# Every norm's inverse root made by ScalarE alone as exp(-ln(mean + eps) / 2)

**Profile.** The page is one execution under the profiler, slowest core; times in us unless marked ns, Lnnn a source line. Parts: engine busy times, 40 slices in busy tenths (PEclk is TensorE's granted clock), DMA queues, the critical chain, the costliest instruction groups (busy, mean ns, idle before and its releaser), DMA issues.

```text
span 2800.7 us, 42757 instructions
## 1 busy us (share of the span) xinstructions
PE 2587.7 (92%) x17783; PEld 2337.7 (83%) x17783; DVE 1771.7 (63%) x2827; ACT 1316.6 (47%) x2335; POOL 193.3 (7%) x223
## 2 busy tenths in 40 slices
PE   3699999999998999999999999999889899997887
PEld 2689898999987888888888879998459599995587
DVE  6967667777867765676566578854334556653254
ACT  2245556554445554555455454444334375443243
POOL 0011111100001000000000020000200200001101
PEclk7899999999999999999999989999779899997688
DMA  9966565679875876886666524455005145551032
GB/s 319 386 191 209 187 198 190 210 257 299 292 229 145 245 213 192 229 231 182 194 186 192 170 95 151 151 174 165 0 20 162 60 151 171 176 177 49 1 121 76
DMA packets 506592, 493.16 MB, mean 176 GB/s; under 512 B 15063, under 2 KB 480366, under 8 KB 506126
## 3 DMA queue, kind: packets, MB, share of 16 engines
q1 hardware_dynamic: 506398, 490.42, 56.1%
HBM read 488.28 MB, written 2.10 MB: 175 GB/s over the span
## 4 chain that ended last, share of the span: by engine, by line
PE 81%; DVE 10%; ACT 4%; DMA 2%; issue 2%; POOL 1%; SPq 0%; DVEq 0%; ACTq 0%
PE bank L457 17%; PE bank L440 14%; PE bank L442 14%; PE bank L441 14%; PE bank L459 9%; DVE acc L1504 2%; PE bank L944 2%; DMA araw<-in_w_ada_dram 2%; PE bank L863 2%; DVE wl L1474 1%; POOL X L2153 1%; ACT wh L994 1%; PE bank L830 1%; DVE t L1840 1%; PE bank L853 1%
## 5 line engine op out<-in xcount | busy, mean ns | idle before, releaser
L1474 DVE TENSOR_TENSOR wl<-wraw,wh 128x512 fp32r<-128x512 f32 x1464 | 1015.0, 701 | 766.7 <-ACT wh L994 764.8
L994 ACT ACTIVATE wh<-wraw 128x512 fp32r<-128x512 f32 x1464 | 914.7, 630 | 1110.2 <-PE bank L442 701.2
L440 PE MATMUL bank<-ah,wh 128*128 128x272 f32 (+1 forms) x3488 | 1021.4, 293 | 40.2 <-DVE wl L1474 15.4
L442 PE MATMUL bank<-ah,wl 128*128 128x272 f32 (+1 forms) x3488 | 1005.1, 288 | 0.0
L441 PE MATMUL bank<-al,wh 128*128 128x272 f32 (+1 forms) x3488 | 1000.6, 287 | 0.0
L440 PEld LDWEIGHTS bank<-ah,wh 128*128 128x128 f32 x3488 | 666.4, 191 | 51.3 <-issue 19.2
L441 PEld LDWEIGHTS bank<-al,wh 128*128 128x128 f32 x3488 | 665.6, 191 | 2.7 <-issue 1.2
L442 PEld LDWEIGHTS bank<-ah,wl 128*128 128x128 f32 x3488 | 665.6, 191 | 0.0
L457 PE MATMUL bank<-pair,wh 128*128 128x512 f32 x1408 | 493.0, 394 | 7.9 <-DVE pair L1578 4.8
L459 PE MATMUL bank<-pair,wl 128*128 128x256 f32 x1408 | 395.7, 281 | 0.0
L457 PEld LDWEIGHTS bank<-pair,wh 128*128 128x128 f32 x1408 | 265.5, 189 | 67.4 <-DVE pair L1578 8.6
(11 more groups left out here) (318 smaller groups left out, 2224.4 us busy)
## 6 DMA issues: line engine op xcount, KB each, us to landing
araw<-in_w_ada_dram SPq DMA_DIRECT2D x192, 512.0 KB, 5.1
wraw<-in_w_ffn_in_dram SPq DMA_DIRECT2D x176, 512.0 KB, 5.3
wraw<-in_w_in_dram SPq DMA_DIRECT2D x74, 1024.0 KB, 6.0
wraw<-in_attn_w_in_dram SPq DMA_DIRECT2D x48, 1024.0 KB, 5.1
wraw<-in_gla_w_in_dram SPq DMA_DIRECT2D x48, 1024.0 KB, 5.3
wraw<-in_w_ffn_out_dram SPq DMA_DIRECT2D x40, 1024.0 KB, 5.3
wraw<-in_w_out_dram SPq DMA_DIRECT2D x16, 1024.0 KB, 7.4
wraw<-in_attn_w_out_dram SPq DMA_DIRECT2D x16, 1024.0 KB, 5.3
```

Of the source, the lines that this page charges most:

```text
L440: pe.e.matmul(out(j), wh, ah(kt), start=first(j, i), stop=False, skip_group_check=True)
L442: m = pe.e.matmul(out(j), wl, ah(kt), start=False, stop=last(j, i), skip_group_check=True)
L994: act.e.activation(k.wh[:, s % RING, :], src, ACT.Copy).then_inc(k["high_made"], 1)
L1474: dve.e.tensor_tensor(k.wl[:, r, :], src, k.wh[:, r, :].bitcast(F32), ALU.subtract).then_inc(k["low_made"], 1)
```

**Starting point.**

- Median of three runs (lowest, highest): 2801.2 us (2788.94, 2806.71)
- The profiled execution: its time, its span: 2801.98 us, 2800.7 us
- Busy: TensorE, VectorE, ScalarE, GpSimd: 92%, 63%, 47%, 7% of the span
- Chain that ended last: TensorE, VectorE, ScalarE: 81%, 10%, 4%
- Reciprocals at line 1526, 8 of 128x256 or 128x272: median 1752 ns
- Reciprocal at line 1526, 1 of 128x1088: 6953 ns
- Reciprocals at line 1929, 24 of 128x272: median 1844 ns
- Sqrt at line 1016, 8; at line 1303, 24: median 474 ns; 470 ns
- Mean granted TensorE clock: 0.936

**Reference program.**

```python
def rmsnorm_2(x, w):
    xf = x.astype(jnp.float32)
    y = xf * lax.rsqrt(jnp.mean(xf * xf, axis=-1, keepdims=True) + NORM_EPS)
    return (y * w.astype(jnp.float32)).astype(x.dtype)
...
    q = apply_axial_rope(rmsnorm_2(q, q_norm), ang_row, ang_col)
    k = apply_axial_rope(rmsnorm_2(k, k_norm), ang_row, ang_col)
...
        h = h + rmsnorm_2(y, post_norm[i])
```

**Patch.** Each Sqrt of ScalarE becomes two activations, Ln(mean + eps) and then Exp(-0.5 times that), the second behind the first through a semaphore. VectorE's reciprocals of the roots are left out; VectorE waits for ScalarE's result instead. The recurrence's multiplication with the root moves from place 75 to place 71 in the order of work beside the weight splits.

```diff
+def act_inverse_root(k, dst, sums, n):
+
+    act = k.act
+    act.after(act.step(act.e.activation(dst, sums, ACT.Ln, bias=k.col[:, 0:1], scale=1.0 / n)))
+    return act.e.activation(dst, dst, ACT.Exp, scale=-0.5)
+
+
 def act_root(k, dst, n):
 
-    k.act.e.activation(dst[:, 0:n], k.b(6, n), ACT.Sqrt, bias=k.col[:, 0:1], scale=1.0 / D).then_inc(k["root_made"], 1)
+    act_inverse_root(k, dst[:, 0:n], k.b(6, n), D).then_inc(k["root_made"], 1)
...
     act.e.activation(k.qk[:, 0, :], q, ACT.Square).then_inc(k["oh_squared"], 1)
     yield at + 68
     act.wait_ge(k["oh_summed"], hf + 1)
-    act.e.activation(k.qk[:, 1, :], k.bank[:, 2:4, :].rearrange("p a b -> p (a b)"), ACT.Sqrt, bias=k.col[:, 0:1],
-                     scale=1.0 / P).then_inc(k["oh_root_made"], 1)
+    act_inverse_root(k, k.qk[:, 1, :], k.bank[:, 2:4, :].rearrange("p a b -> p (a b)"), P).then_inc(k["oh_root_made"], 1)
...
         act.wait_ge(k["heads_summed"], i + 1)
         if i >= 2:
             act.wait_ge(k["head_made"], i - 1)
-        act.e.activation(k.rsh[:, i % 2, :], k.b(4 + i % 2), ACT.Sqrt, bias=k.col[:, 0:1],
-                         scale=1.0 / P).then_inc(k["head_root_made"], 1)
+        act_inverse_root(k, k.rsh[:, i % 2, :], k.b(4 + i % 2), P).then_inc(k["head_root_made"], 1)
...
     act.wait_ge(k["head_sums_made"], 4)
     sums = proj[:, 0:8:2, :]
-    act.e.activation(sums, sums, ACT.Sqrt, bias=k.col[:, 0:1], scale=1.0 / 512).then_inc(k["head_sums_made"], 1)
+    act_inverse_root(k, sums, sums, 512).then_inc(k["head_sums_made"], 1)
...
-def dve_reciprocal(k, ap, sem, value):
-    dve = k.dve
-    dve.wait_ge(sem, value)
-    dve.after(dve.step(dve.e.reciprocal(ap, ap)))
...
-    dve_reciprocal(k, k.rs[:, 0:S], k["root_made"], 1)
+    dve.wait_ge(k["root_made"], 1)
...
     rs = k.qk[:, 1, :]
-    for h in range(4):
-        yield at + 70 + h
-        dve.wait_ge(k["oh_root_made"], hf + 1)
-        m = dve.step(dve.e.reciprocal(rs[:, h * S:(h + 1) * S], rs[:, h * S:(h + 1) * S]))
-    yield at + 75
-    dve.after(m)
+    yield at + 71
+    dve.wait_ge(k["oh_root_made"], hf + 1)
     dve.e.tensor_tensor(q, q, rs, ALU.mult).then_inc(k["oh_normed"], 1)
...
-    dve_reciprocal(k, k.rs[:, 0:n], k["root_made"], root)
+    dve.wait_ge(k["root_made"], root)
...
     if stage is not None:
-        dve_reciprocal(k, k.rs2[:, 0:m_n], k["root_made"], root + 1)
+        dve.wait_ge(k["root_made"], root + 1)
...
     def turn_end(i):
         r, s = k.rt[:, i % 2, :], k.rsh[:, i % 2, :]
         dve.wait_ge(k["head_root_made"], i + 1)
-        rooted = dve.step(dve.e.reciprocal(s, s))
         dve.wait_ge(k["head_sined"], i + 1)
         dve.wait_ge(k["head_cosed"], i + 1)
         dve.e.tensor_tensor(r, r, k.t4[:, i % 4, :], ALU.add).then_inc(k["head_crossed"], 1)
         dve.wait_ge(k["head_crossed"], i + 1)
-        dve.after(rooted)
         dve.e.tensor_tensor(k.proj2[:, i, :], r, s, ALU.mult).then_inc(k["head_made"], 1)
...
-    dve_reciprocal(k, proj[:, 0:8:2, :], k["head_sums_made"], 5)
+    dve.wait_ge(k["head_sums_made"], 5)
```

**Effect.** Change in run time: +0.92%.

The changed kernel takes 2823.32 us (median of six runs, 2818.27 to 2829.11); the kernel before takes 2798.55 us in six runs on the same chips (2788.94 to 2806.71). The ratio is 1.0092, with a 95% interval of 1.0074 to 1.011: the change costs some 25 us. The profiled execution is the quickest of the six, 2818.27 us with a span of 2817.0 us, so the two traces stand only 16.3 us apart.

The account below looks back on a forecast made before the run. The prediction took the loop of ScalarE and VectorE to set the pace in the head groups, 15.6 us against TensorE's 14.0: +15 us there and -3.7 us elsewhere, about +11 us, 2813 us, range 2796 to 2832.

Parts of the forecast that it names:

- Two loads per root: Head norms of the attention input projection: Ln and Exp each load a table of 1.28 us, root 0.47 to about 3.5 us.
- The length of the ring: Head groups of the attention input projection: the loop of ScalarE and VectorE sets the pace, 15.6 us against 14.0.
- ScalarE's idle 4.15 us in a group before: Attention input projection, kernel before: ScalarE idle 4.15 us at one place per group, because VectorE's reciprocals hold up the eviction.
- Ten groups, less a lead of 1 us: Attention input projection: ten groups lose 1.6 us each, less about 1 us of lead, +15 us.
- The wide reciprocal of the linear attention's norm: Reciprocal of 6.95 us on the path: 1.28 + 1.20 + 6.95 becomes 1.28 + 1.20 + 1.28 + 1.20, -4.5 us.
- The last root: Last root of the kernel: it loads no table before the change, so the change costs +1.3 us.
- The first reciprocal: The first reciprocal, of 1.75 us, goes: -1.8 us.
- The recurrence's norms: Norms of the recurrence (hgrn): they lie behind TensorE, with no term in the sum.
- The root ahead of the feed-forward part: Root before the feed-forward: it loads no table before the change, so the change costs +1.3 us.
- +15: Head groups of the attention input projection: ten groups at 1.6 us each, less about 1 us of lead, slower by 15 us.
- -3.7 us: Roots and norms outside the head groups: their gains and losses together, faster by 3.7 us.

**Why the prediction was right, and where its size was off.**

The forecast was slower by about 11 us, with the loss in the head norms of the attention input projection; the kernel is slower by about 25 us (0.9%), and the main cause is that one. **Each of the 24 head roots loads two activation tables of 1.28 us, because Ln and Exp come from different sets. Four loads per group of columns make the ring of ScalarE and VectorE (ScalarE's copies and roots, VectorE's splits behind them, and the eviction that lets ScalarE go on) 16.30 us long where TensorE needs 14.00 us. The twelve head groups and the one behind them take 205.1 us instead of 179.9: 25.2 us, ten intervals of 2.3 us and 2.2 us at the two ends.** With Ln and Exp of every root served by one set and everything else as in the changed kernel, the time fell from 2823.3 to 2784.6 us; with the two roots of a group sharing their loads, two instead of four, it fell to 2796.6 us; with the head roots alone put back to Sqrt and reciprocal, to 2794.8 us; and with the head roots alone changed in the kernel before, it rose to 2831.1 us.

Point by point:

- *Two loads per root, read from the kernel's other Ln and Exp.* Right: 70 loads for 35 roots, 1283 ns each. The Trainium skill, ScalarE: Activation LUTs, section Table sets: the hidden batching unit, lists ln and then exp as one load, since one set holds both. The traces agree that there is such a set (the roots ran on it without a load between), but where the loads were placed automatically each function took its own set, 35 loads for Ln and 35 for Exp: a load must be counted in the trace, not by which sets exist.
- *The length of the ring, estimated at 15.6 us.* The mechanism held and this term was mis-sized: it is 16.30 us. ScalarE's part, from the first square to the end of the second root, was estimated at 10.8 us and took 10.75 us (1692.53 to 1703.28). The tail, two splits of ScalarE and VectorE's five steps, was estimated at 4.8 us and took 5.55 us. In it two of VectorE's operations are slow: a pair of splits takes 1.76 us where another takes 1.28 us, and the rotation's sum 0.90 us where its first one takes 0.43 us. Just there GpSimd makes its two cosine products (1704.27 to 1706.11 us). No run was made for this, but the slow step moves with the products: in the kernel before they lie beside the rotation's multiplication with the root, which takes 0.88 us there and 0.44 us elsewhere, while the sum takes 0.40 us and the next pair of splits 1.28 us. The Trainium skill, GPSIMD Engine Reference, section Specifications, says that GpSimd and VectorE contend when a VectorE instruction has two inputs in SBUF; both slow ones have two, and this trace agrees.
- *ScalarE's idle 4.15 us in a group before, put down to VectorE's reciprocals.* Only in part. The last 1.0 us of one reciprocal lies in it, and with no reciprocal left 3.47 us still stand there, behind VectorE's splits, the rotation's end and the eviction.
- *Ten groups, less a lead of 1 us.* From eviction to eviction ten intervals grew by 2.3 us each, so ten was right. No lead shows: the intervals ahead of and behind these ten grew too, by 0.4, 0.9 and 0.9 us. So 25.2 us instead of 15.
- *The wide reciprocal of the linear attention's norm, -4.5 us.* Right for the norm itself: 9.5 us became 4.9. Of these 4.6 us 1.2 were lost again just behind it: TensorE's first products took 0.43 us each, instead of 0.29, for 5.8 us where they had for 3.3 us, at a granted clock of 0.66 (2692.2 to 2702.3 us) against 0.81 (2677.0 to 2686.0 us) before. So 3.4 us remain.
- *The last root, +1.3 us.* Wrong: it cost nothing. ScalarE had waited 1.28 us there for TensorE's sums, and its first load now falls into that wait; the second load and Exp take as long as the reciprocal did. From the end of the last square to VectorE's next step were 3.57 us before and are 3.54 us after.
- *The first reciprocal, -1.8 us.* Not to be seen: the stretch that holds it takes 423.7 and 424.8 us with the reciprocal, and 423.1 to 425.0 us without it.
- *The recurrence's norms, said to lie behind TensorE, 0 us.* Wrong, and in favour of the change: the stretches behind the two norms are shorter by 3.0 us and 1.3 us in each of the traces that have the change there, and equal in both that have not. Four reciprocals of 1.75 us stood between VectorE's splits there, and TensorE waited 1.7 us for splits behind the first of these norms, three times; after the change it waited once, for 1.1 us. That is 0.6 us of the 3.0; VectorE's splits are 1.9 us ahead by 449 us, and 1.2 us more are won between 462 and 470 us, where TensorE's granted clock was 0.77 before and 0.87 after. No run parts these.
- *The root ahead of the feed-forward part, +1.3 us.* The stretch with it and the feed-forward part grew by 1.7 us in the changed kernel, and by 4.0 us in two other kernels that have this part of the change. Of this 1.4 us are there by 868 us, about as forecast. The rest comes between 868 and 1037 us, where TensorE is busy without a gap before, after and with the head roots put back, and takes 0.4 and 2.4 us longer in the latter two; why stays open.

Added up over the two traces, the head groups cost 25.2 us, the core of the attention mixer behind them took 3.2 us less after the change (as it did with the head roots put back, so the head groups are not the reason), and the rest gained 5.7 us: together 16.3 us, the difference of the spans. The forecast had +15 and -3.7 us. Both were too small, so one error hid part of the other. That the second came as near as it did is luck: the first reciprocal's gain is not to be seen and part of the wide norm's was lost again, while the last root was free and the recurrence's norms gained 4.3 us.

The medians stand 24.8 us apart (20.7 to 30.8 us by the interval), 8.5 us more than the two spans do. Part of that goes with the granted clock of whole runs. Four of the changed kernel's six runs had a mean clock of 0.935 and took 2822.1 to 2829.1 us; the two of 25 runs of the kernel before with that clock took 2806.4 and 2807.8 us, some 19 us less, while the median of the 25 is 0.938. Whether the change lowers the clock or these six runs happened to have less of it stays open.

**What to carry to other kernels.**

An activation's price on ScalarE includes the table that its neighbours leave behind. Here two functions in turn cost two loads each time, though one set could serve both, so look for ACT_TABLE_LOAD behind the same pair elsewhere in the trace, group calls by function, or load the common set by hand. And work taken off one engine in a ring of two must be weighed by the length of the ring: here VectorE's two reciprocals of 1.84 us cost a group at most 0.09 us (14.00 us with them, 13.91 us with the roots from one set and no reciprocal), while 2.3 us too many on the ring cost 25.2 us in all.

**What the runs showed of the hardware.**

The core of the attention mixer, some 120 us of small matrix products, differs from trace to trace with the granted clock of TensorE, and no run ties that to the change. In the view of stretches, the kernel with the head roots alone changed:

```profile
1974.30:2035.50 61.20, 49.47 (x141) 24.39 (x142) 19.30 (x74) 20.82 (x68) 13.65 (x25) 0.62 0.06 18
2035.50:2096.70 61.20, 52.34 (x145) 25.20 (x143) 17.40 (x65) 17.57 (x60) 12.89 (x23) 0.58 0.00 0
```

and the changed kernel:

```profile
1959.40:2021.90 62.50, 48.49 (x215) 30.55 (x214) 24.72 (x80) 24.83 (x72) 13.55 (x25) 0.81 0.17 51
2021.90:2084.40 62.50, 51.13 (x160) 26.02 (x159) 19.48 (x72) 18.91 (x64) 13.19 (x23) 0.68 0.00 1
```

A mean of 0.58 to 0.81 is a mixture of the two levels, 1.2 and 2.4 GHz (0.50 and 1.00). With the head groups alike, the stretch from the root ahead of the attention mixer to the root after it took 585.2 us in the first and 577.5 us in the second: 7.7 us for nearly the same work, less than the spread between runs of the kernel before (18 us in six).

An operation of VectorE with two inputs in SBUF takes longer in these traces when one of GpSimd's products is running as it starts. In the kernel before, a product started at 1759.13 us and the multiplication with the root at 1759.21 us, and it took 0.88 us; the same one at 1755.45 us, with no product beside it, took 0.44 us. In the changed kernel the products come beside the sum, which takes 0.90 us, and the multiplication takes 0.44 us. In the kernel with one table set they lie beside the eviction, which reads PSUM, and sum and multiplication take 0.43 and 0.44 us.

A table load costs 1283 ns and little else: a load began within 0.02 us of the end of the activation ahead of it (1696.97 behind 1696.95), and the next activation 0.01 us behind the load. The Trainium skill, ScalarE: Activation LUTs, section What ACT_TABLE_LOAD costs, adds about 1380 ns of drain to every switch of sets. No such gap stands in this trace: an estimate by that figure makes a group's four switches 5.5 us dearer than the ring shows.
